# Loading expert weights with row k·128+p on partition p, instead of eight neighbouring rows, in a two-block transformer kernel

**Profiler page.** How to read it: one execution, slowest core, us unless ns; L and a number is a source line. 1 busy time by engine, 2 the same in 40 slices (tenths; PEclk the granted TensorE clock), 3 DMA queues, 4 the chain that set the end, 5 groups by cost and what they waited for, 6 DMA issues and landing times.

```text
span 1345.4 us, 14800 instructions
## 1 busy us (share of the span) xinstructions
PE 1250.6 (93%) x6028; PEld 705.3 (52%) x6028; DVE 404.5 (30%) x966; ACT 293.8 (22%) x627; POOL 18.8 (1%) x27
## 2 busy tenths in 40 slices
PE   4899999999989999899899798999999999999993
PEld 2446435654465446657687477544454444445432
DVE  1211008851230000590429923121122121122213
ACT  0000028860130001471310333111111111111102
POOL 0000000000001000120000000000000000000000
PEclk8799998999989999899999897999999999999996
DMA  8921520025233222428624656669999999999950
GB/s 300 389 108 63 188 103 23 1 104 210 99 136 102 91 97 73 149 37 281 224 95 156 250 209 254 253 253 422 429 429 429 429 428 429 429 429 429 429 249 35
DMA packets 80782, 310.81 MB, mean 231 GB/s; under 512 B 17872, under 2 KB 18203, under 8 KB 68440
## 3 DMA queue, kind: packets, MB, share of 16 engines
q1 hardware_dynamic: 77792, 309.56, 58.6%
q10 hardware_dynamic: 2856, 0.33, 0.2%
q0 software_dynamic: 80, 0.15, 0.0%
HBM read 308.86 MB, written 1.17 MB: 230 GB/s over the span
## 4 chain that ended last, share of the span: by engine, by line
PE 71%; DMA 18%; ACT 5%; DVE 3%; SPq 2%; issue 1%; ACTq 0%; DVEq 0%
PE ps L538 22%; DMA ring<-in_w_exp_up 16%; PE ps L771 11%; PE ps L638 8%; PE ps L534 6%; PE ps L602 3%; PE ps L592 3%; PE ps L798 3%; PE ps L656 3%; PE ps L493 3%; ACT probT L909 3%; PE ps L744 2%; PE ps L753 2%; PE ps L582 1%; PE ps L502 1%
## 5 line engine op out<-in xcount | busy, mean ns | idle before, releaser
L538 PE MATMUL ps<-U,ring 128*128 128x256 f32 (+1 forms) x928 | 298.9, 483 | 10.8 <-ACT U L935 5.5
L538 PEld LDWEIGHTS ps<-U,ring 128*128 128x128 f32 x928 | 178.2, 193 | 124.8 <-issue 103.5
L771 PE MATMUL ps<-ring,prob 128*64 128x512 f32 x976 | 217.8, 593 | 6.0 <-DMA ring<-in_w_exp_up 5.2
L771 PEld LDWEIGHTS ps<-ring,prob 128*64 128x64 f32 x976 | 71.5, 137 | 144.4 <-issue 131.4
L798 PE MATMUL ps<-ring,prob 128*64 128x512 f32 x512 | 113.4, 595 | 0.0
L638 PE MATMUL ps<-U,ring 128*128 128x256 f32 (+1 forms) x384 | 110.9, 451 | 0.0
L638 PEld LDWEIGHTS ps<-U,ring 128*128 128x128 f32 x384 | 72.7, 190 | 36.6 <-issue 30.1
L534 PE MATMUL ps<-ring,U 128*128 128x512 f32 (+1 forms) x224 | 83.1, 531 | 0.0
L1479 DVE TENSOR_TENSOR prob<-ps,prob 128x512 f32<-128x512 f32 x16 | 17.2, 1077 | 203.2 <-PE ps L771 203.2
L798 PEld LDWEIGHTS ps<-ring,prob 128*64 128x64 f32 x512 | 35.3, 137 | 66.6 <-issue 66.6
L744 PEld LDWEIGHTS ps<-bias,U 128*128 128x128 f32 x512 | 61.2, 199 | 13.7 <-issue 13.7
(11 more groups left out here) (197 smaller groups left out, 945.0 us busy)
## 6 DMA issues: line engine op xcount, KB each, us to landing
ring<-in_w_exp_down SPq DMA_DIRECT2D x32, 2048.0 KB, 12.2
ring<-in_w_exp_up SPq DMA_DIRECT2D x31, 2048.0 KB, 17.3
ring<-in_w_exp_gate SPq DMA_DIRECT2D x30, 2048.0 KB, 15.4
ring<-in_w_ada SPq DMA_DIRECT2D x12, 2048.0 KB, 13.0
ring<-in_w_mod SPq DMA_DIRECT2D x12, 2048.0 KB, 8.3
ring<-in_b_w_in SPq DMA_DIRECT2D x8, 2048.0 KB, 7.9
ring<-in_a_w_in SPq DMA_DIRECT2D x5, 2048.0 KB, 19.8
ring<-in_w_in SPq DMA_DIRECT2D x5, 2048.0 KB, 8.2
```

Of the source, the lines that this page charges most:

```text
L538: last = mm(ps[:, b, 0:wid], w[:, col:col + P], src[:, k, 0:wid], start=(k == 0), stop=(k == KT - 1))
L771: last = mm(ps[x * CAP:(x + 1) * CAP, 2 + i, :], xg[:, k, x * CAP:(x + 1) * CAP], chunk(n, 2 * i + x)[0][:, k, :], start=(k == 0), stop=(k ...
```

**Old kernel.**

- median of three runs: 1344.94 us
- profiled execution: 1347.59 us
- its span, first to last instruction: 1345.4 us
- TensorE busy: 1250.6 us, 93%
- VectorE busy: 404.5 us, 30%
- ScalarE busy: 293.8 us, 22%
- HBM read: 308.86 MB
- DMA packets: 80782
- mean granted TensorE clock: 0.958

**Task.**

```
def hier_moe(h, w_rg, b_rg, w_re, b_re, w_gate, w_up, w_down):
    # each token picks one of 4 groups, then 2 of the 8 experts in it (32 experts in all)
    ...
    def expert_block(args):
        xblk, e = args
        return (jax.nn.silu(xblk @ w_gate[e]) * (xblk @ w_up[e])) @ w_down[e]
    ...
# w_gate, w_up: (32, 1024, 512); w_down: (32, 512, 1024); all fp32
```

**Change tried.** The expert loads take the row order of L376: partition p receives row k·128+p. The two reorderings that undid the old order are gone: `take_rows` and the hidden product become plain copies and products over 512 values in a row. Nothing else differs; the number of instructions and the waits are the same.

```
-                        sp.dma_start(view.rearrange("p k n -> p (k n)"),
-                                     w[bass.ds(e + x, 1)].rearrange("e (p k) n -> p (e k n)", p=P)
+                        sp.dma_start(view, w[bass.ds(e + x, 1)].rearrange("e (k p) n -> p (e k) n", p=P)
                                      ).then_inc(landed, 16)
...
             def take_rows(b):
                 act.wait_ge(h2r_turn, b + 1)
-                dst = h2rows[:, b // 2, :].rearrange("q (j p) -> q j p", j=KT)[:, :, (b % 2) * 64:(b % 2 + 1) * 64]
-                a(dst, ps[:, 1 + b, :].rearrange("q (p j) -> q j p", j=KT), ACT.Copy).then_inc(h2r_ok, 1)
+                a(h2rows[:, b // 2, (b % 2) * 512:(b % 2 + 1) * 512], ps[:, 1 + b, :], ACT.Copy).then_inc(h2r_ok, 1)
...
-                v.tensor_tensor(hid.rearrange("s (k p) -> s k p", k=4), ps[:, 3, :].rearrange("s (p k) -> s k p", k=4),
-                                sgl.rearrange("s (p k) -> s k p", k=4), ALU.mult).then_inc(hid_ok, 1)
+                v.tensor_tensor(hid, ps[:, 3, :], sgl, ALU.mult).then_inc(hid_ok, 1)
```

**Estimate beforehand.** The expert loop was taken as nearly balanced, bound by DMA (29.37 us a pair, TensorE 28.63). Loads +31.6, hidden product −0.4, take_rows nothing: 1344.94 + 31.2 = 1376 us, overall range 1362 to 1386.

**Outcome.** Change in run time: +2.5%.

The changed kernel takes 1380.13 us, the median of four runs (1379.46 to 1380.99), beside 1346.03 us for the kernel before in the same series. The ratio is 1.0253, 95% interval 1.0236 to 1.0270: slower by 2.5%. The forecast was 1376 us with a range of 1362 to 1386.

The account below looks back on a forecast made before the run.

Parts of the forecast that it names:

- 2 KB pieces at 387 GB/s, 4 KB pieces at 410: Expert loads: gate or up transfers go from 4.89 to 5.42 us, down transfers to 5.11 us by straight line.
- 31.90 us a pair: Expert loop: four transfers of 5.42 and two of 5.11 us set a pair's period, against 29.37 before.
- 150,414 packets: Packet count on the profile page: expert loads need 81,920 packets in place of 12,288.
- First wait at pair 4, about 970 us: TensorE's first waits for an up load come at pair 4, where before they begin after 1003 us.
- 13 sets, one landing, and the gaps close: 417.6 us: Pair 2's down loads to pair 15's up load: 13 × 31.90 + 2.9 us, 31.6 more than before.
- L1479 falls to 691 ns and saves 0.4 us once; take_rows nothing: Hidden product falls from 1076 ns, on the chain only in pair 15; take_rows' plain copy put at nothing, ±0.1 us each.
- SP's stalls cost nothing: SP held in issuing 2 KB-piece loads in the loop: counted as nothing, covered by the full queue.
- The clock falls and costs 1.7 us once: TensorE's clock halves after 3.3 us waits; only the cost after the last up load shows: 1378 us.
- the short-queue rates: Rival for the loop's loads: lone-transfer rates, 404 and 403 GB/s at 2 KB, 30.8 us a pair, 1362 us; chance 0.12.
- the case without influence: Rival: piece size doesn't matter in expert loads, 4.89 us a transfer, 29.37 us a pair, 1344.5 us; chance 0.05.
- The rule of 512 B for line rate: Skill page's least transfer for line rate, cited for the no-influence case of the expert loads; that case's chance 0.05.
- The long low clock: Rival: TensorE at half rate for most of a pair, 33.6 us at ten pieces' worth, 1396 us; chance 0.08.

Follow-up runs that it names:

- the kernel with nine slots and the new order: Changed kernel with free tensors K, G and Q as three more load slots through the first pass, loops written out: 1372.80 us, ratio 1.0196 on the kernel before.
- the average of the five: Last up matmuls in profiles of the change, gate and up alone, 4 KB pieces, nine slots in new order, 2 KB at short distance: 8.64 us on average.
- extras: Unneeded matmuls added to the changed kernel before up-weight waits: six 1420.78 us, three 1384.85, six on alternate halves 1383.82, those in pair 15 alone 1380.17.
- the kernel with 2 KB pieces at short distance: Changed kernel with each partition reading rows 7p+2k (3p+2k for down), pieces two rows apart, in place of 128k+p: 1379.09 us, ratio 1.0242 on the kernel before.

**Why the prediction held, and where it was off.**

The mechanism, the place and the size of its main term are shown. By its own steps:

- *2 KB pieces at 387 GB/s, 4 KB pieces at 410.* Both hold. The 4 KB rate, the one that no row of before gave, was measured alone at 410, and alone in the down matrices as 0.46 us a pair where the sum has 0.44.
- *31.90 us a pair.* Measured over twelve periods: 1320.10 − 937.00 = 383.1 us, 31.93 each.
- *150,414 packets*: counted. *First wait at pair 4, about 970 us*: missed by one pair. TensorE already waits a moment for pair 3's up load at 937.0 us (it took 7.11 us in its stalled form), and for pair 4's at 968.97.
- *13 sets, one landing, and the gaps close: 417.6 us.* From 901.36 to 1320.10 us it is 418.7 us. 0.8 us of the miss lies before the first landing, 0.3 in the twelve periods.
- *L1479 falls to 691 ns and saves 0.4 us once; take_rows nothing.* 692 ns and 593 ns measured, and the kernel with these parts alone is no faster.
- *SP's stalls cost nothing.* They came: two up loads take 7 to 10 us to issue in the loop, where they took 0.81 us. The periods are the sum of the transfers all the same, so the step holds for the change. For the kernel with nine slots and the new order it isn't settled.
- *The clock falls and costs 1.7 us once.* It fell after four of the twelve waits ahead of the last, 1.70 us each time, hidden as forecast. In the last pair it cost 2.8 us in the profiled execution, and 1.5 us on the average of the five. The term was left out of the 1376, though the text gave 1378 with it; it belonged in the sum at nearly its whole price. The rest of the tail, from the end of the hidden product on, was 1.3 us longer than before (48.3 against 47.0 us). That isn't shown to be the change's doing: the kernel with the loads of before and the plain compute has 48.0 us there.

The profiled execution can be closed: start of pair 2's down loads −2.7 us (901.36 against 904.08, in work that the change doesn't touch), run of transfers +32.7, tail after the last up landing +3.8, together 33.8, which is 1379.2 − 1345.4. The sum had +31.6 for the run and −0.4 for the tail, and nothing for the start. That an earlier start and a longer tail, −2.7 and +4.2 us beyond the sum, nearly cancel is luck. The start goes with the kernel: 904.0 to 904.3 us in the three profiles with 16 KB gate and up pieces in six slots, 901.4 to 902.5 in the four with 2 KB pieces and no extras ahead of it. Yet TensorE's work of this kernel is already 1.3 us earlier at some 106 us of the span, long before any expert load, so the pieces can't do it by their transfers; the cause stayed open. The rest of the distance to 1380 is where the baseline stood: 1344.94 was a median of three, and over 15 later runs the kernel before has 1346.42, which alone moves the forecast to 1377.6.

The rivals: the short-queue rates (30.8 us a pair) and the case without influence (29.4) are ruled out by 31.93. In that case's favour stood the neighbourhood of the pieces in HBM: the change reads whole rows without gaps and still needs 31.93 us a pair, and the kernel with 2 KB pieces at short distance shows that the distance plays no part either. The rule of 512 B for line rate in the Trainium skill, "DMA: Bandwidth & Descriptors", Specifications, doesn't describe this loop: 2 KB pieces reach 0.90 of the rate of 16 KB pieces, and even 8 KB pieces stay 1.5% below. The long low clock didn't come: the lowest value for a pair is 0.95.

**What to carry to other kernels.**

Where a loop is as near to its DMA bound as this one (TensorE 28.63 us, loads 29.37), the length of the contiguous piece behind each partition is a tuning parameter: choose which rows of a contracted dimension go to which partition so that each partition reads one long stretch, and pay for it with a reordering on an engine that waits anyway. Read the rate of a piece size from any full-queue stretch of the same trace, and interpolate time per piece, not rate. And when the loads of a nearly balanced loop are late, look for idle buffers that let them start earlier before shortening them: three tensors that lay free took off 6.6 us.

**What the runs showed of the hardware that was not expected.**

- Time per piece is a straight line in its size over a factor of eight: with an engine's share of 1/16, 84.7 ns at 2 KB, 160 at 4 KB, 311 at 8 KB, 611 at 16 KB, that is about 9.5 ns for each piece and 37.6 ns for each KB of 1024 bytes.
- With 2 KB pieces an up load holds SP for 4.8 us in the median and up to 6.5 us in the change, and for up to 13.4 us with nine slots; with 16 KB pieces, in the kernel before, it takes 0.33 us and at most 0.43.
- fp32 matmuls of 64 columns on alternate halves of the array run side by side: those of a pair's two experts start within 0.03 us of each other in the traces, and six extras took 2.58 us against 5.14 us for six on one half.
- A wait of about 3 us for weights made TensorE's clock fall in some pairs and not in others of one execution, and when it did it cost 1.70 us nearly every time. Shorter waits can do it too: with 4 KB pieces the last one was 1.95 us, and the granted clock behind it was 0.62 over 3.2 us.
